# A decoder trunk on eight cores: four ones-matmuls on pair sums in place of eight in eleven RMSNorms

**Profile.** One profiled execution on the slowest core, in us unless ns is written; L12 is line 12 of the kernel. 1 busy time (PEld: TensorE's weight loads), 2 busy tenths in 40 slices (PEclk: granted clock), 3 DMA queues, 4 the chain that ended last, 5 costly groups with the idle time before them and its releaser, 6 DMA issues.

```text
span 2874.2 us, 45374 instructions; the slowest of 8 cores (2842.8 to 2874.2 us)
## 1 busy us (share of the span) xinstructions
PE 2748.7 (96%) x17287; PEld 1341.7 (47%) x17576; DVE 1552.7 (54%) x2036; ACT 1143.9 (40%) x1840; POOL 476.6 (17%) x546
## 2 busy tenths in 40 slices
PE   5899999999999999999999999999999999999998
PEld 2445555444444445444444555544444444454444
DVE  4663346663465446687266434666526634467652
ACT  3542235442363225564065222544326522255541
POOL 1100000342100011143100000014310001112330
PEclk9999999999999999999999999999999999998899
DMA  9745644676664566543865546448667557763332
GB/s 190 148 84 92 107 90 71 108 127 136 142 115 84 94 112 100 92 74 65 182 155 110 92 80 114 66 82 139 98 137 153 87 88 110 116 100 49 60 66 81
DMA packets 113060, 301.70 MB, mean 105 GB/s; under 512 B 12688, under 2 KB 37392, under 8 KB 112784
## 3 DMA queue, kind: packets, MB, share of 16 engines
q0 software_dynamic: 62784, 226.59, 47.9%
q1 hardware_dynamic: 50064, 72.20, 9.4%
HBM read 477.55 MB, written 27.87 MB: 176 GB/s over the span
## 4 chain that ended last, share of the span: by engine, by line
PE 80%; DVE 7%; ACT 4%; issue 4%; DMA 3%; SPq 1%; DVEq 0%; ACTq 0%
PE PSA L351 65%; PE PSA L790 10%; PE PSA L424 1%; PE PSA L625 1%; DMA EDS<-st_d 1%; PE PSA L758 1%; DVE FT L1792 1%; DVE HB L1513 1%; DVE ARENA L1614 1%; DMA XT<-xpT 1%; DVE ARENA L1551 1%; ACT ARENA L1094 1%; ACT L1039 0%; DMA XT<-o_yp 0%; DVE XT L1724 0%
## 5 line engine op out<-in xcount | busy, mean ns | idle before, releaser
L351 PE MATMUL PSA<-HB,WS 128*128 128x512 bf16 x6720 | 1544.6, 385 | 39.0 <-DVE FT L1792 8.1
L351 PEld LDWEIGHTS PSA<-HB,WS 128*128 128x128 bf16 x6912 | 673.3, 99 | 845.3 <-issue 139.0
L1792 DVE SCALAR_TENSOR_TENSOR FT<-PSA,PP,FT 128x1023 f32<-128x1023 f32 (+1 forms) x352 | 434.3, 1277 | 175.4 <-ACT HF L1260 172.6
L351 PE MATMUL PSA<-ARENA,WS 128*128 128x512 bf16 x2008 | 464.7, 379 | 7.7 <-ACT FT L1215 3.1
L1256 ACT ACTIVATE FT<-PSA,PP 128x1024 f32<-128x1024 f32 x176 | 210.8, 1204 | 272.6 <-POOL ARENA L2128 157.4
L1180 ACT ACTIVATE FT<-PSA 128x1024 f32<-128x1024 f32 x128 | 131.1, 1024 | 448.6 <-PE PSA L351 448.6
L351 PEld LDWEIGHTS PSA<-ARENA,WS 128*128 128x128 bf16 x2048 | 198.6, 98 | 237.5 <-issue 6.6
L790 PE MATMUL PSA<-ARENA,WS 128*128 128x512 bf16 x1377 | 303.9, 379 | 1.8 <-DVE XS L1824 0.2
L1699 DVE TENSOR_TENSOR FT<-PSA,FT 128x1024 f32<-128x1024 f32 x96 | 117.6, 1225 | 298.8 <-PE PSA L351 298.8
L2128 POOL TENSOR_TENSOR ARENA<-FT 128x1024 bf16<-128x1024 f32 x88 | 208.0, 2363 | 278.2 <-ACT FT L1269 271.8
L790 PEld LDWEIGHTS PSA<-ARENA,WS 128*128 128x128 bf16 x1408 | 136.9, 98 | 163.9
(11 more groups left out here) (224 smaller groups left out, 2265.7 us busy)
## 6 DMA issues: line engine op xcount, KB each, us to landing
WS<-w_in POOLq DMA_DIRECT2D x128, 512.0 KB, 7.4
WS<-w_up POOLq DMA_DIRECT2D x88, 512.0 KB, 7.2
WS<-w_br POOLq DMA_DIRECT2D x32, 512.0 KB, 6.9
WS<-ckT POOLq DMA_DIRECT2D x32, 512.0 KB, 6.8
WS<-w_down POOLq DMA_DIRECT2D x32, 512.0 KB, 6.9
WS<-cvN POOLq DMA_DIRECT2D x32, 512.0 KB, 10.5
FT<-CU SPq DMA_DIRECT2D x96, 135.0 KB, 3.4
XT<-xpT SPq DMA_DIRECT2D x16, 512.0 KB, 6.1
```

Of the source, the lines that this page charges most:

```text
L351: ins = q.e.matmul(out, lhs, rhs, start=(i == 0), stop=(i == len(terms) - 1))
L1792: q.e.scalar_tensor_tensor(out=fw(r)[:, s:GW], in0=of("up", p.i, j, a)[:, 0:GW - s], scalar=ppc(l, "ffn_conv_w", jc * 3 + k), in1=fw(r)[:, ...
```

**Starting point.**

| | before |
|---|---|
| time, median of 3 runs | 2852.15 us (2850.89 to 2853.28) |
| the profiled execution's own time | 2875.76 us |
| span of the profiled core (slowest) | 2874.2 us |
| spans of the eight cores | 2842.8 to 2874.2 us |
| TensorE (PE) busy | 2748.7 us, 96% |
| VectorE (DVE) busy | 1552.7 us, 54% |
| ScalarE (ACT) busy | 1143.9 us, 40% |
| TensorE's share of the chain that ended last | 80% |

**Reference program.**

```python
def rmsnorm(x, g):
    xf = x.astype(jnp.float32)
    y = xf * lax.rsqrt(jnp.mean(xf * xf, axis=-1, keepdims=True) + EPS)
    return (y * g.astype(jnp.float32)).astype(x.dtype)

def decoder_layer(x, ...):
    h = rmsnorm(x, g_mix)                      # "n1"
    ...                                        # four mixers, merge
    x = x + m @ w_mix_out
    q = (rmsnorm(x, g_xattn) @ w_q)...         # "n2"
    ...                                        # attention into 256 memory tokens
    x = x + o @ w_xo
    up, new_f = causal_dwconv(rmsnorm(x, g_ffn) @ w_up, ...)   # "n3"
    ...
    x = x + (jax.nn.silu(fa) * fb) @ w_down
# after the last layer
y_prompt = rmsnorm(xp, g_final)                # "nf"
```

**Modification.** In eleven norms of tile A the squares go to fp32 scratch (SQF, two buffers of 2 chunks) instead of HB. Two VectorE additions each add two buffers, chunk by chunk, into four bf16 chunks of HB: chunks 0+2, 1+3, 4+6 and 5+7. `pe_ms` then runs four matmuls. The norms are n1 of passes 1 to 3, n2 of passes 1 and 3, n3 of all four passes, and nf of passes 2 and 3. The square u = 2 waits for the first addition, as it reuses its buffer.

```diff
@@ -380,11 +380,16 @@
             for uk, j in ukeys:
                 pe.mark("unit", *uk)
 
+        def paired(p, nm, t):
+
+            return t is TA and (nm in ("n3", "nf") or nm == "n2" and p.s_ffn or nm == "n1" and p.i > 0)
+
         def pe_ms(q, p, nm, t, o=None):
-            q.wait_ge(*act.at("sq", nm, p.i, t.name, 3))
+            pairs = paired(p, nm, t)
+            q.wait_ge(*(dve.at("sqsum", nm, p.i, t.name, 1) if pairs else act.at("sq", nm, p.i, t.name, 3)))
             if o is None:
                 o = take(q, "ms", nm, p.i, t.name)
-            mms(q, PSA[:, o:o + NT], [(ONES[:, 0, :], HB[:, c, t.cols]) for c in range(8)]).then_inc(*pe.inc("ms", nm, p.i, t.name))
+            mms(q, PSA[:, o:o + NT], [(ONES[:, 0, :], HB[:, c, t.cols]) for c in range(4 if pairs else 8)]).then_inc(*pe.inc("ms", nm, p.i, t.name))
 
         def pe_ms_s(q, p, nm):
             q.wait_ge(*act.at("sq", nm, p.i, "S", 3))
@@ -1000,7 +1005,17 @@
         def act_sq(q, p, nm, t, u):
             x_ready(q, p, nm, t, u)
             src = fblk(2 * u, 2)[:, :, 0:NT] if nm == "nf" and t is TA else XT[:, 2 * u:2 * u + 2, t.cols]
-            q.e.activation(HB[:, 2 * u:2 * u + 2, t.cols], src, AF.Square).then_inc(*act.inc("sq", nm, p.i, t.name, u))
+            out = HB[:, 2 * u:2 * u + 2, t.cols]
+            if paired(p, nm, t):
+                out = SQF[:, (u % 2) * 1024:(u % 2) * 1024 + 1024].rearrange("p (c n) -> p c n", c=2)
+                if u == 0 and p.s_mix and nm != "n1":
+                    q.wait_ge(mkv_out[0], 64 * (p.l + 1))
+                    q.wait_ge(mkv_out[1], 64 * (p.l + 1))
+                if u == 0 and nm == "n1" and p.l == NL - 1 and p.i == 3:
+                    q.wait_ge(*dve.at("sqsum", "nf", p.i - 1, t.name, 1))
+                if u >= 2:
+                    q.wait_ge(*dve.at("sqsum", nm, p.i, t.name, 0))
+            q.e.activation(out, src, AF.Square).then_inc(*act.inc("sq", nm, p.i, t.name, u))
 
         def act_stat(q, p, nm, t):
             out = STN if nm == "nf" and t is TA else STAT[:, t.cols]
@@ -1513,6 +1528,12 @@
                 q.e.scalar_tensor_tensor(out=HB[:, c, t.cols], in0=XT[:, c, t.cols], scalar=ppc(p.l, gname, c), in1=STAT[:, t.cols],
                                          op0=ALU.mult, op1=ALU.mult).then_inc(*dve.inc("hb", nm, p.i, t.name, c))
 
+        def dve_sqsum(q, p, nm, h):
+
+            q.wait_ge(*act.at("sq", nm, p.i, "A", 2 * h + 1))
+            q.e.tensor_tensor(out=HB[:, 2 * h:2 * h + 2, TA.cols], in0=SQF[:, 0:1024].rearrange("p (c n) -> p c n", c=2),
+                              in1=SQF[:, 1024:2048].rearrange("p (c n) -> p c n", c=2), op=ALU.add).then_inc(*dve.inc("sqsum", nm, p.i, "A", h))
+
         def dve_hb_s(q, p, nm, gname):
             q.wait_ge(*act.at("rs", nm, p.i, "S"))
             for c in range(8):
@@ -1834,9 +1855,18 @@
             dve_dn_s(q, p, 1)
             dve_res(q, p, "dn", TA, 2)
             dve_res(q, p, "dn", TA, 3)
+            nxt = PASSES[p.i + 1] if p.i + 1 < len(PASSES) else None
             if p.l == NL - 1:
+                dve_sqsum(q, p, "nf", 0)
+                dve_sqsum(q, p, "nf", 1)
                 dve_final(q, p, TA)
+            elif nxt is not None:
+                dve_sqsum(q, nxt, "n1", 0)
             dve_res(q, p, "dn", TB, 2)
+            if nxt is not None:
+                if p.l == NL - 1:
+                    dve_sqsum(q, nxt, "n1", 0)
+                dve_sqsum(q, nxt, "n1", 1)
             dve_dn_s(q, p, 2)
             if p.i + 1 < len(PASSES):
                 dve_hb(q, PASSES[p.i + 1], "n1", TA, "g_mix")
@@ -1948,6 +1978,10 @@
         def dve_attention(q, p):
             for u in range(4):
                 dve_res(q, p, "mix", TA, u)
+                if u == 2 and paired(p, "n2", TA):
+                    dve_sqsum(q, p, "n2", 0)
+            if paired(p, "n2", TA):
+                dve_sqsum(q, p, "n2", 1)
             dve_res(q, p, "mix", TB, 0)
             dve_hb(q, p, "n2", TA, "g_xattn", 0, 3)
             dve_res(q, p, "mix", TB, 1)
@@ -1986,8 +2020,10 @@
             dve_prob(q, p, TB, 3)
             for u in range(1, 4):
                 dve_res(q, p, "xo", TA, u)
+            dve_sqsum(q, p, "n3", 0)
             dve_o(q, p, TB, 0)
             dve_o(q, p, TB, 2)
+            dve_sqsum(q, p, "n3", 1)
             if p.s_ffn:
                 dve_res_s(q, p, "xo")
             dve_res(q, p, "xo", TB, 0)
```

**Estimate beforehand.** The prediction took TensorE, busy for 96% of the span, to bound the kernel. Its terms, +1.8 +1.5 +1.4 saved and -1.5 -5 lost, made about 2 us slower: 2854 us, range 2848 to 2861.

**Outcome.** About level: a run takes 0.24% more time than it did.

| | before | after |
|---|---|---|
| time, median of 10 runs each, taken side by side | 2853.71 us | 2860.3 us |
| ratio | | 1.0024, 95% interval 1.0015 to 1.0033 |
| the profiled execution's own time | 2875.76 us | 2857.04 us |
| span of the profiled (slowest) core | 2874.2 us | 2855.5 us |

The kernel became slower by 0.24%, some 6.8 us. The comparison leaves out the executions in which a die ran disturbed.

What follows compares the result with a forecast made beforehand.

Steps and rivals of the forecast that it cites:

- n1 of pass 3: In that norm the third square waits some 2.5 us for an addition queued behind the final scaling; net loss 1.5 us.
- The chain of squares and additions at nf: In the final norm, additions and squares queued after the residual addition start the matmuls near 2844.1, 3.4 us later.
- What follows the wait: At the final norm, 3.4 us later less 0.9 saved loses 2.5 us, twice: 5 us; no slower clock was counted.
- The saving elsewhere: n3: nothing in passes 0 and 2, about 0.7 us each in 1 and 3; n2 0.9 twice; n1 passes 1, 2 at most 0.9 each.
- The forecast's strongest way to a slower time: Squares and additions also exposed in n3 and n1, VectorE reaching them late: seven norms lose another 1 us or more, about 2862 us.
- The first term: In eleven norms, four ones-matmuls dropped each, 44 at 0.22 to 0.24 us, save about 10 us.

**Why the prediction was right about the place and too low by some 5 us.**

The norms are named as in the program: n1 ahead of the mixers, n2 ahead of the attention, n3 ahead of the feed-forward part, nf the final one. The forecast was 2854 us, range 2848 to 2861, some 2 us slower than before, with "no difference above 0.2%" as the likeliest case. Measured were 2860.3 us, ratio 1.0024 (1.0015 to 1.0033): 6.8 us slower, near the top of the range, and on the side to which the forecast gave a chance of 0.20.

**The main cause.** In the final norm of tile A in passes 2 and 3, the third and fourth squares and both pair additions stand one behind the other after the last residual addition, because the third square needs the buffer that the first addition frees, and that addition was put behind the residual addition. TensorE idles 3.4 to 3.8 us at the norm's matmuls and then runs at 1.2 GHz for a while. The two norms cost 3.80 and 3.70 us net of their dropped matmuls, by the mean lag of the cores' VectorE instructions behind the kernel before, and 1.67 us in n1 of pass 3, against 3.5 us that the other eight norms give. With nf alone changed the kernel lost 10 us in its cores' mean (ratio 1.0035); with the first addition ahead of the residual addition, and all else of the change kept, the two cost 0.36 and 0.37 us and the ratio was 0.9999 (0.9989 to 1.0009).

**The chain of squares and additions at nf: right.** The forecast summed residual addition, addition, two squares, addition and hand-overs to a start of the norm's matmuls 3.4 us later. In the traces they start 3.30 us later after that residual addition in both passes (5.93 us behind it in place of 2.63), and TensorE's wait is 3.4 to 3.8 us.

**What follows the wait: missing, and this is the step that failed.** The forecast put 2.5 us on each nf, the wait less four matmuls, as if matmuls behind a wait ran as fast as before. They ran at 1.2 GHz at first: the norm's four and the next 32 took 9.38 us in place of 7.93. With the wait filled by 14 dummy matmuls the clock stayed at 2.4 GHz and each nf cost 2.44 us, which is the forecast's term (3.30 less 0.86). So the term was 1.3 us short, twice, 2.6 us in all. The Trainium skill (TensorE: Matmul & The Clock Gate, section "What's actually happening") says that the throttled clock is the default, and that activity releases it. The traces agree with that: of the final norms 16 of 16 fell to half clock after waits of 3.4 to 3.8 us, and none of 16 after waits of 1.4 to 1.6 us with the first addition moved, nor with the wait filled.

**n1 of pass 3: right, with a second clock fall hidden.** Forecast were a wait of 2.5 us and a net loss of 1.5, measured a loss of 1.67. The wait was only 1.28 us on seven cores and 1.91 on one, since TensorE, slowed behind nf of pass 2, came there later. Where nf no longer slowed it, with the first addition moved or the wait filled, the wait was 2.37 us, and on 13 of 16 cores the clock fell there instead, for 1.7 us beyond the 1.67. So of the clock's cost at nf of pass 2 nothing is gained by filling that wait alone: nf and n1 together lost 5.5 us in the whole change and 5.6 us with the wait filled.

**The saving elsewhere: a little too high.** n1 of passes 1 and 2 were to give up to 0.9 us each and gave 0.87 and 0.86. n3 of passes 0 and 2 were to give nothing and gave 0.05 each, since the wait ahead of the projection grew from 0.61 to 1.42 us, nearly as much as four matmuls give. n3 of passes 1 and 3 were put at 0.7 and gave 0.41 each. n2 was put at 0.9 twice and gave 0.45 and 0.40: there TensorE waits 0.21 us for the second addition (core 3, pass 1); where the other 0.2 us goes wasn't tested. The forecast's sum had 4.7 us for these eight norms, the account has 3.5.

**The sum.** The forecast's terms make +1.8 us, the account of the whole change +5.7. The 3.9 us between them are 2.6 for the clock behind nf, 1.2 for the saving and 0.2 for n1 of pass 3, less 0.1 for the wait at nf.

**The forecast's strongest way to a slower time: not what happened.** It gave about 2862 us, near the measured time, for additions exposed in n3 and n1 that cost each of seven norms 1 us or more. Of these seven, six gained 0.05 to 0.87 us and only n1 of pass 3 lost.

**The first term, 10 us saved by 44 matmuls: true only in their own durations.** With four matmuls left out and no additions, the norms gained 8.2 us by the trace, but the cores' mean fell by 5.5 to 6.1 us and the time by 0.07 to 0.15%. With these matmuls alone left out that is all that the time gave; what the additions cost comes on top.

**What stays open.** The account of the whole change ends at +5.7 us and the ratio says +6.8. In the four variants on one chip the cores' mean lies 1.8 to 2.6 us above the sum of their norms, whatever they change. In three of them (all but the one with the eight other norms) 0.5 to 1.5 us of this is a lowered clock right behind n1 of pass 3, which the sum leaves out. Whether the rest belongs to the one profiled execution of before or to clock changes that follow small shifts wasn't settled.

**What to carry to other kernels.**

When work moves from the engine that bounds the kernel to another, ask at each place what the bounding engine does until the moved work is done, not how idle the other engine is on average: 16 of the 22 additions here took back only 2.8 of the 6.3 us that their norms' dropped matmuls gave by themselves, while the two norms of four others lost 7.5 us and that of the last two 1.7. A scratch buffer that is used twice in a chain ties its second writer to the first reader's place in program order; moving that reader ahead of one instruction gave back all but 0.7 of 7.5 us, though 1.2 us of it went again at the next norm. And a wait in a stream of dense matmuls is to be priced with the slower matmuls that can follow it: here 1.3 to 1.4 us on top of waits of 3.4 to 3.8 us, and 1.7 us on top of most waits of 2.4 us. A wait that is shortened or filled also brings TensorE sooner to the next one: here that grew from 1.3 to 2.4 us, and the clock fell behind it instead.

**What the runs showed of the hardware.**

- In the final norm of tile A the granted clock was at 1.2 GHz behind 16 of 16 waits of 3.4 to 3.8 us with the whole change and behind 13 of 16 with nf alone changed, and at 2.4 GHz behind 16 of 16 waits of 1.4 to 1.6 us and 16 of 16 of 0.4 to 0.8 us (those filled with dummy matmuls). Dummy matmuls, whose result was thrown away, kept the clock up.
- In n1 of pass 3 it fell to 1.2 GHz behind 13 of 16 waits of 2.37 us and behind none of 8 waits of 1.3 to 1.9 us. The fall cost 1.7 us.
- The length of one wait doesn't decide alone. In the kernel before, core 3 waited 1.48 us at 2249.9, after a run of short matmuls against the identity with waits of 0.17 to 0.49 us between them, and was granted 1.2 GHz from 2250.3 on.
- Removing matmuls without adding any wait lowered the mean granted clock on two chips, from 0.992 to 0.990 and 0.991, with stretches at 0.8 on some cores and not on others (as in the kernel before for 159 us on two cores, and in the variants with additions for 15 to 45 us on some); 8.2 us of saving in the norms were 5.5 to 6.1 us in the cores' mean.
- An fp32 addition of 1024 columns with bf16 output took VectorE 1218 ns, as one with fp32 output (1226 ns).
